# One of four weight sums of each down unit moves from GpSimd to VectorE

### Which function is being tuned?

```python
D_MODEL = 1024
D_FF = 4 * D_MODEL
...
x = x + jnp.square(jax.nn.relu(_rms_norm(x, g_mlp) @ w_up)) @ w_down
```

### What was edited?

In the down units the fourth sum leaves GpSimd's list and enters VectorE's. VectorE already has a function of the same name and content, used going up. Its place in VectorE's list is after the strip at which the piece for m = 2 of the unit becomes due, behind that strip's own residual add and ahead of the splits of hidden operands. It waits, as before, for the low part of that piece and for the unit's third sum.

```diff
--- before.py
+++ after.py
@@ -2320,12 +2320,6 @@
             pool.tensor_tensor(W[:, 1], W[:, 0], A[:, 0], ALU.subtract).then_inc(S["wsum"], 1)
             pool.tensor_tensor(A[:, 2], A[:, 0], A[:, 2], ALU.subtract).then_inc(S["wsum"], 1)
 
-        def last_weight_sum(r):
-            A, W = raw(r), sums(r)
-            pool.wait_ge(S["wlo_p"], U.done(r, 2))
-            pool.wait_ge(*since("wsum", 4 * r + 3))
-            pool.tensor_tensor(A[:, 1], A[:, 1], W[:, 1], ALU.subtract).then_inc(S["wsum"], 1)
-
         def feed():
             piece_lo(2)
             piece_lo(3)
@@ -2333,9 +2327,7 @@
                 for x in U.pieces_after.get(n, ()):
                     piece_lo(x)
                     of, product = U.order[x]
-                    if product == 2 and of >= NPAIR:
-                        last_weight_sum(of)
-                    elif product == 5 and NPAIR - 1 <= of < NU - 1:
+                    if product == 5 and NPAIR - 1 <= of < NU - 1:
                         weight_sums(of + 1)
                 if n == 0:
                     add_squares(KD - 1)
@@ -2524,6 +2516,10 @@
                             last_weight_sum(r + 1)
                 elif (r, m) == (NPAIR, 2):
                     hidden_sums(r - 1)
+                for x in U.pieces_after.get(n, ()):
+                    of, product = U.order[x]
+                    if product == 2 and of >= NPAIR:
+                        last_weight_sum(of)
                 for b, j in U.hidden_after(n):
                     hidden_lo(b, j)
                 if m == 3 and r > NPAIR and (r - NPAIR) % 2 and (r - NPAIR) // 2 < KD:
```

### What did one profiled run look like?

The page is one execution under the profiler, slowest core; times in us unless marked ns, Lnnn a source line. Parts: engine busy times, 40 slices in busy tenths (PEclk is TensorE's granted clock), DMA queues, the critical chain, the costliest instruction groups (busy, mean ns, idle before and its releaser), DMA issues.

```text
span 2024.7 us, 35438 instructions
## 1 busy us (share of the span) xinstructions
PE 1997.1 (99%) x14076; PEld 1953.1 (96%) x14076; DVE 1192.9 (59%) x1791; ACT 893.0 (44%) x1609; POOL 788.2 (39%) x623
## 2 busy tenths in 40 slices
PE   8999999999999999999999999999999899999999
PEld 6999999999999999999999999999999899999999
DVE  7444665665664524777711535776767667777655
ACT  7445544544442234666511145443434544444521
POOL 1211111111111122222222135555555999999841
PEclk9999999999999999999999999999999999999999
DMA  8225344344354311111111243344344655444142
GB/s 285 64 88 187 126 159 153 101 162 154 98 186 178 102 63 48 48 48 46 43 42 52 65 139 102 132 148 146 139 153 177 219 171 160 141 148 150 53 149 86
DMA packets 99817, 248.52 MB, mean 123 GB/s; under 512 B 22827, under 2 KB 35479, under 8 KB 97571
## 3 DMA queue, kind: packets, MB, share of 16 engines
q1 hardware_dynamic: 99652, 246.25, 36.3%
HBM read 193.70 MB, written 54.87 MB: 123 GB/s over the span
## 4 chain that ended last, share of the span: by engine, by line
PE 86%; POOL 7%; DVE 3%; DMA 2%; issue 1%; ACT 0%; SPq 0%; POOLq 0%; DVEq 0%; ACTq 0%
PE ps L1846 29%; PE ps L1246 24%; PE ps L1913 23%; POOL dn_lo L2309 4%; PE ps L1285 2%; PE ps L1326 2%; DMA dn_raw<-w_ds 1%; PE ps L1317 1%; PE ps L1301 1%; POOL dn_sum L2320 1%; POOL dn_raw L2321 1%; PE ps L1940 1%; PE ps L1858 1%; PE ps L1258 1%; POOL dn_sum L2318 1%
## 5 line engine op out<-in xcount | busy, mean ns | idle before, releaser
L1246 PE MATMUL ps<-act_lo,w_hi 128*128 128x352 f32 x1056 | 350.9, 332 | 0.2
L1246 PE MATMUL ps<-act_hi,w_lo 128*128 128x352 f32 x1056 | 339.8, 322 | 0.0
L1246 PE MATMUL ps<-act_hi,w_hi 128*128 128x352 f32 x1056 | 339.0, 321 | 0.0
L807 POOL TENSOR_TENSOR w_lo<-w_raw,w_hi 128x1024 fp32r<-128x1024 f32 (+1 forms) x44 | 105.0, 2386 | 560.9 <-ACT w_hi L833 560.9
L2291 POOL TENSOR_TENSOR w_lo<-w_raw,w_hi 128x1024 fp32r<-128x1024 f32 (+1 forms) x54 | 130.4, 2414 | 426.9 <-ACT w_hi L1978 426.9
L1246 PEld LDWEIGHTS ps<-act_lo,w_hi 128*128 128x128 f32 x1056 | 198.4, 188 | 2.2 <-DVE qkt L1006 1.0
L1246 PEld LDWEIGHTS ps<-act_hi,w_hi 128*128 128x128 f32 x1056 | 199.3, 189 | 0.1
L1246 PEld LDWEIGHTS ps<-act_hi,w_lo 128*128 128x128 f32 x1056 | 198.2, 188 | 0.0
L1913 PE MATMUL ps<-op_lo,dn_hi 128*128 128x264 f32 x896 | 184.6, 287 | 10.7 <-POOL dn_lo L2309 6.9
L1913 PE MATMUL ps<-op_lo,up_hi 128*128 128x264 f32 x896 | 183.7, 286 | 2.4 <-DVE hid_stage L2450 2.2
L2463 DVE TENSOR_TENSOR x_res<-x_res,ps 128x528 f32<-128x528 f32 x208 | 141.4, 698 | 74.9 <-PE ps L1913 74.0
(11 more groups left out here) (324 smaller groups left out, 4360.3 us busy)
## 6 DMA issues: line engine op xcount, KB each, us to landing
hid_raw<-hid_dram SPq DMA_DIRECT2D x56, 528.0 KB, 4.0
w_raw<-w_qkv SPq DMA_DIRECT2D x36, 512.0 KB, 5.0
hid_dram<-hid_stage SPq DMA_DIRECT2D x16, 1056.0 KB, 5.0
probs_bc<-probs_dram SPq DMA_DIRECT2D x8, 2048.0 KB, 9.3
up_raw<-w_us SPq DMA_DIRECT2D x32, 512.0 KB, 6.4
dn_raw<-w_ds SPq DMA_DIRECT2D x64, 256.0 KB, 3.8
hid_dram<-hid_stage SPq DMA_DIRECT2D x16, 792.0 KB, 3.5
kcache<-kc SPq DMA_DIRECT2D x16, 512.0 KB, 6.0
```

The lines of the kernel that those rows point to most:

```text
L807: pool.tensor_tensor(w_lo[:, b % 2, 0:nk], w_raw[:, b % 2, 0:nk], w_hi[:, b % 2, 0:nk].bitcast(F32), ALU.subtract).then_inc(S["wlo"], 1)
L1246: ins = pe.matmul(pj[c][:, 0:CH], w[:, b % 2, k], x[:, k, c * CH:(c + 1) * CH], start=k == 0 and x is act_lo, stop=k == KD - 1 and w is w_lo)
```

### What were the times without the change?

| what | value |
|---|---|
| time, median of 3 runs | 2023.6 us (2023.09 to 2027.05) |
| the profiled execution's own time | 2026.53 us |
| its span | 2024.7 us |
| TensorE matmul busy | 1997.1 us, 99% |
| VectorE busy | 1192.9 us, 59% |
| ScalarE busy | 893.0 us, 44% |
| GpSimd busy | 788.2 us, 39% |
| 1600 to 1700 us: GpSimd, VectorE, TensorE busy | 94.43, 67.62, 94.70 us |
| 1700 to 1800 us: GpSimd, VectorE, TensorE busy | 93.39, 71.46, 98.36 us |
| 1800 to 1900 us: GpSimd, VectorE, TensorE busy | 90.73, 67.67, 100.00 us |

### Did it help?

The edit cost 0.99% of the run time.

The kernel with the change took 2044.85 us (median of 5, 2042.24 to 2046.96) against 2024.62 us before: a ratio of 1.0099, 95% interval 1.0088 to 1.0109, about 20 us slower. The profiled execution's span grew from 2024.7 to 2042.5 us. Up to 1540 us nothing differs (TensorE busy 339.69 and 339.70 us of the 340 from 1200 on); all of the loss lies behind that.

What follows compares the result with a forecast made beforehand. The prediction took GpSimd's low parts as the limit ahead of 1753.51 us, TensorE from then on. A cost of 8 us less 5 us kept gave 3 us more: 2026.5 us, between 2017 and 2036.

Steps and rivals of the forecast that it cites:

- new tie: Down units: VectorE, after strip n, waits for GpSimd's low part eight strips ahead, emptying no chain until then; some 8 us once.
- slower case: Wait also delays the last chains going up and nothing of GpSimd's saving survives the DMA; some 11 us more, 2034 us.
- the 8 us: Cost paid once for VectorE's wait on GpSimd: 5.9 us of lead, two residual adds of 0.7 us and the sum.
- four strips of lead: Lead GpSimd must now have where it had none: about four strips at 1.47 us each, 5.9 us.
- some 5 us would come back from GpSimd's relief: Units up to 1753 us: GpSimd loses a 1090 ns subtraction per unit; 0.3 us a unit kept, the weight DMA ending last.
- GpSimd's low parts limit the down units up to 1753 us: Ahead of 1753.51 us TensorE waited 6.9 us for GpSimd's low parts in eight waits; at most some 12 us can return.
- nothing would change after 1753 us: After 1753 us GpSimd has lead enough and TensorE is the limit, so no gain or loss there.

### Why was the prediction wrong?

The main cause: the moved sum was put into VectorE's list ahead of the add that empties the chain of strip (r, 6), TensorE's product for m = 6 of unit r, and TensorE waits for that add before strip (r, 5), with one strip of about 1.47 us between. With the same sum on the same engine, but placed just behind that add, the kernel took 2023.75 us against 2025.57 us before (ratio 0.9991); just ahead of it 2033.58 us (1.0036); where the change put it, one more add and, in most units, a split further ahead, 2044.85 us (1.0099). Part of the loss is a lower clock of TensorE behind its longer stalls, worked out below as about 5 us.

That a wait of VectorE on GpSimd would be a new tie, and cost some 8 us once, was right in kind: 8.5 us were lost by unit 17, and a run in which VectorE only waited there and moved no work lost 4.8 us by then, 2034.54 us in all (1.0040). But the tie struck at the last chains going up, where TensorE's wait grew from 2.23 to 5.68 us. The prediction had kept that for its slower case only. That the 8 us came so near is luck: it was reckoned as four strips of lead, two adds and the sum, whereas TensorE's wait at the last chain going up grew by 3.5 us, the one ahead of strip (16, 3) from 0.41 to 3.34 us, and the rest, some 2 us, fits a lower clock behind these waits, which the prediction had put at nothing.

That some 5 us would come back from GpSimd's relief was wrong, and so was what it rested on, that GpSimd's low parts limit the down units up to 1753 us. With the sum on VectorE but behind the add of (r, 6), GpSimd's standing for ScalarE's casts between 1626 and 1926 us rose from 8.3 to 31.9 us and TensorE's waits only went from 4.8 to 4.1 us. The waits put down to GpSimd in the kernel before were read as they were labelled. In its timeline (start us, duration, instruction, idle before it and what ended it) one of them looks so:

```profile
1739.75 1.81 DVE L2496 TENSOR_TENSOR op_lo<-hid_raw,op_hi 128x1056 fp32r<-128x1056 f32 x1
...
1741.48 1.92 DVE L2463 TENSOR_TENSOR x_res<-x_res,ps 128x528 f32<-128x528 f32 x3
...
1742.79 0.74 POOL L2309 TENSOR_TENSOR dn_lo<-dn_sum,dn_hi 128x256 fp32r<-128x256 f32 x1
1742.89 0.48 PE L1913 MATMUL ps<-op_lo,dn_hi 128*128 128x264 f32 x2 [1.27 <-POOL dn_lo L2309]
```

The low part named was still being made when TensorE went on (1742.79 + 0.74 us). The second of the three adds ended at 1741.48 + 2/3 x 1.92 = 1742.76 us, 0.13 us ahead of TensorE. The others are no different. The trace holds every low part and every add of the down units, so each can be given its strip by its place in the list. Each of TensorE's ten waits of over 0.15 us between 1590 and 1760 us ended 0.10 us after the VectorE add that its strip needed; the low part that it needed had been made 6.5 to 10.6 us before. The wait of 2.42 us that ended at 1587.92 us came as shortly after a copy of ScalarE's (1587.23 + 0.59 us). None ended with a low part. So VectorE was already late there before the change, and every further 0.4 to 0.9 us ahead of these adds came out of TensorE's time. What made the adds themselves late before about 1620 us stays open: at 1606.55 us VectorE had stood 3.72 us for a cast of ScalarE's, and whether GpSimd had a part in that was not followed.

That nothing would change after 1753 us was wrong. The prediction counted VectorE's sum once, in the 8 us, and not again in every unit; its slower case, 11 us more, held no loss in every unit either. A run in which VectorE made an unused subtraction of the same size at that place, without any wait, lost 0.52 us a unit from unit 22 to 47 and took 2038.42 us (1.0065). The change lost 0.40 us a unit there, 10.1 us.

The Trainium skill, PSUM — Partial Sum Buffer, Engine vs sequencer instructions, says that VectorE's queue is strictly first in, first out. The trace of the kernel after the change agrees: the add of a strip that had ended at about 1705.2 us ended at 1708.84 us, behind a sum and a split that TensorE did not need yet.

### What carries over to other kernels?

An engine that empties PSUM works to deadlines, and its share of busy time (some 70% here) says nothing of them: ahead of placing anything in its list, find the adds that TensorE waits for next, and put other work behind them. Work that waits for another engine stands best where its wait is long over; the same 0.6 us a unit cost 20 us in all at one place and nothing two strips later. And before relieving an engine that a wait is put down to, compare the end of that wait, to a tenth of a microsecond, with the ends of every other engine's operations that TensorE's next strip waits for.

### What did the runs show of the hardware that was not expected?

TensorE's stalls were followed by a lower clock in some cases: after standing 2.00 us until 1708.97 us it worked from 1709 to 1712 us at a granted clock of 0.50, the 1.2 GHz level, with 14 matmuls in 3 us (kernel after the change, busy time by stretch, columns TensorE, its weight loads, VectorE, ScalarE, GpSimd, then clock, DMA share and GB/s):

```profile
1709.00:1712.00 3.00, 3.00 (x14) 3.00 (x15) 0.48 (x1) 0.02 (x1) 1.60 (x3) 0.50 0.89 328
```

In the run in which GpSimd kept the sum and VectorE made an unused subtraction at the same place, after standing 2.11 us until 1706.10 us, it went on at full clock, 24 matmuls in 3 us:

```profile
1706.00:1709.00 3.00, 2.90 (x24) 2.94 (x25) 1.31 (x2) 0.42 (x1) 2.40 (x5) 1.00 0.93 327
```

So a part of a stall's price is paid behind it, and not always. How much it was here can be worked out: the granted clock of the kernel after was 0.91, 0.97 and 0.97 from 1540 to 1600, 1600 to 1650 and 1700 to 1750 us, against 0.94, 1.00 and 1.00 before, and up to 1900 us it was the same otherwise. That is 60 x 0.03 + 2 x 50 x 0.03 = 4.8 us of full clock, of the 17.8 us by which the span grew.

VectorE's 128 x 256 subtraction took between 0.41 and 0.98 us, and GpSimd's low part of the same size between some 0.7 and 1.8 us, the long ones while the other engine was at work; but many short ones had work of the other engine beside them too. The Trainium skill, SBUF — State Buffer, Who interferes with whom, gives as the one cause of contention between engines a port pair that VectorE and GpSimd share, an exclusive lock. That could make the long durations; no run here separated it from other causes.
